# A new order for units 0 to 3, and eps carried in a column of x's rows

**Trace summary.** How to read it: one execution, slowest core, us unless ns; L and a number is a source line. 1 busy time by engine, 2 the same in 40 slices (tenths; PEclk the granted TensorE clock), 3 DMA queues, 4 the chain that set the end, 5 groups by cost and what they waited for, 6 DMA issues and landing times.

```text
span 658.5 us, 10999 instructions; the slowest of 8 cores (655.1 to 658.5 us)
## 1 busy us (share of the span) xinstructions
PE 629.5 (96%) x3180; PEld 297.5 (45%) x3180; DVE 344.6 (52%) x590; ACT 345.8 (53%) x582; POOL 269.5 (41%) x322
## 2 busy tenths in 40 slices
PE   5899889999999999999999999999999999999993
PEld 4365434444444444444444444444444444444441
DVE  3477787544444555454445544454445444454554
ACT  4678634655554555555554555555555344444452
POOL 2157234533554336423653336323653236422443
PEclk8999989999999999999999999999999999999998
DMA  8999975743353455543354345554233222242122
GB/s 243 325 322 316 243 202 155 236 116 92 97 161 88 120 129 160 128 129 104 75 159 105 104 128 160 129 128 128 80 103 91 60 70 88 81 112 67 64 97 96
DMA packets 73129, 90.43 MB, mean 137 GB/s; under 512 B 52704, under 2 KB 53728, under 8 KB 73072
## 3 DMA queue, kind: packets, MB, share of 16 engines
q1 hardware_dynamic: 22288, 75.31, 34.3%
q10 hardware_dynamic: 49632, 12.33, 11.7%
q0 software_dynamic: 1152, 2.10, 1.9%
HBM read 62.02 MB, written 17.48 MB: 121 GB/s over the span
## 4 chain that ended last, share of the span: by engine, by line
PE 86%; DVE 4%; DMA 4%; issue 2%; ACT 2%; DVEq 0%; POOLq 0%; POOL 0%; SPq 0%; ACTq 0%
PE PB L426 45%; PE PB L520 17%; PE PB L513 17%; PE PB L528 4%; DMA xn<-xs 2%; DMA xn<-xp 1%; PE PB L478 1%; DMA hbT<-hb 1%; PE TR L454 1%; PE PB L488 1%; DVE wgb L1072 1%; DVE tA L961 0%; DVE tA L958 0%; ACT winA L768 0%; DVE yT L1006 0%
## 5 line engine op out<-in xcount | busy, mean ns | idle before, releaser
L426 PE MATMUL PB<-hnT,winA 128*128 128x512 bf16 x992 | 225.9, 381 | 3.2 <-DVE hnT L893 2.3
L1242 POOL TENSOR_TENSOR st<-st,nh 128x1 f32<-128x1 f32 x99 | 58.0, 585 | 258.6 <-DVE st L876 126.2
L426 PEld LDWEIGHTS PB<-hnT,winA 128*128 128x128 bf16 x992 | 97.1, 98 | 120.7 <-issue 6.6
L520 PE MATMUL PB<-wgb,hbT 128*128 128x512 bf16 x528 | 119.5, 379 | 2.4 <-DVE hbT L902 1.8
L426 PE MATMUL PB<-hnT,winB 128*128 128x512 bf16 x512 | 117.3, 382 | 0.0
L513 PE MATMUL PB<-woutb,yT 128*128 128x512 bf16 x512 | 115.7, 379 | 1.3 <-DVE yT L1006 1.2
L1326 POOL TENSOR_TENSOR xo<-xo,th 128x1024 f32<-128x1024 f32 x32 | 75.3, 2353 | 26.7 <-DVE th L916 26.7
L520 PEld LDWEIGHTS PB<-wgb,hbT 128*128 128x128 bf16 x528 | 51.3, 98 | 65.5 <-issue 4.7
L909 DVE TENSOR_TENSOR xo<-PB,xo 128x512 f32<-128x512 f32 x66 | 45.5, 691 | 62.0 <-PE PB L513 62.0
L513 PEld LDWEIGHTS PB<-woutb,yT 128*128 128x128 bf16 x512 | 49.9, 98 | 62.0 <-issue 1.9
L426 PEld LDWEIGHTS PB<-hnT,winB 128*128 128x128 bf16 x512 | 50.4, 99 | 60.6 <-issue 1.6
(11 more groups left out here) (125 smaller groups left out, 601.3 us busy)
## 6 DMA issues: line engine op xcount, KB each, us to landing
xn<-xp SPq DMA_DIRECT2D x32, 512.0 KB, 6.1
xo<-xp SPq DMA_DIRECT2D x32, 512.0 KB, 3.7
yp<-xo SPq DMA_DIRECT2D x31, 512.0 KB, 3.1
xo<-w_in SPq DMA_DIRECT2D x9, 512.0 KB, 12.8
pin<-ppT SPq DMA_DIRECT2D x8, 512.0 KB, 5.4
yT<-w_in SPq DMA_DIRECT2D x6, 512.0 KB, 10.8
xo<-w_gate SPq DMA_DIRECT2D x4, 512.0 KB, 15.2
woutb<-w_out POOLq DMA_DIRECT2D x8, 256.0 KB, 18.7
```

What stands on the lines that cost most here:

```text
L426: mm = e.matmul(dst[:, 0:n], lhsT=wts[:, c, k, r * 128:(r + 1) * 128], rhs=src[:, k, 0:n], start=(k == 0), stop=(k == 7))
L520: mm = e.matmul(b[:, :], lhsT=hbT[:, k, :], rhs=wgb[:, k, hf * 512:(hf + 1) * 512], start=(k == 0), stop=(k == 7))
L1242: e.tensor_tensor(out=col, in0=col, in1=nh[:, :], op=ALU.pow).then_inc(done, 1)
```

**Starting point.**

| | us |
|---|---|
| median of 3 runs | 662.46 (lowest 661.89) |
| the profiled execution's own time | 660.08 |
| its span (slowest core) | 658.5 |
| PE busy | 629.5 (96%) |
| DVE busy, ACT busy, POOL busy | 344.6, 345.8, 269.5 |
| chain that ended last: PE | 86% |

**Computes.**

```python
hn = rmsnorm(h, g_mix); proj = hn @ w_in            # h*rsqrt(mean(h*h)+EPS)*g, EPS = 1e-6
hA, bA, cA, zA, vB, zB = split(proj)                # six parts of 512
u = cA * hA;  yA = bA * conv3(u) * silu(zA)         # 3-tap causal convolution, with history
yB = (pool_w @ (window_mean(vB) - vB)) * pool_scale * silu(zB)   # windows 2, 4, 8, 16
h = h + concat(yA, yB) @ w_out
h = h + (p @ w_ple) * sigmoid(rmsnorm(h, g_ple) @ w_ple_gate)
y = rmsnorm(h, g_final)                             # and the new conv and pooling states
```

**Patch.** Three things change together. Each row of x in the staging tiles is given four more columns, filled once with 0.032 = 32 sqrt(1e-6); the squares read 1025 columns with a scale of 1/32 (2/32 for the gate's norm), so that the sum is mean plus eps, and the `stat` steps on VectorE are gone: GpSimd's power follows ScalarE's square directly. The order of the work in and around units 0 to 3 is changed on every engine, and the issue of the w_out load moves behind two more powers. w_ple is no longer staged and converted by VectorE: it is loaded by GpSimd's queue straight to bf16, and the factor of 0.5 goes to p.

```diff
 # tensor program
-            def proj(dst, wts, c, r, src, n, done):
+            def proj(dst, wts, c, r, src, n, done, landing=False):
                 for k in range(8):
+                    if landing and k % 2 == 0:
+                        wait_converted(e, ("in", c, k // 2))
...
                     if n == 0:
                         proj_as_landed(n)
                     else:
-                        if n < 4:
-                            for st in range(4):
-                                wait_converted(e, ("in", c, st))
-                        proj(take("A", n, 0), winA, c, 0, src, 512, pe_a)
+                        proj(take("A", n, 0), winA, c, 0, src, 512, pe_a, n < 4)
...
-                    if n in (2, 3):
-                        n_transposes(2 * n + 1)
+                    if n == 3:
+                        n_transposes(7)
...
+                if n == 2:
+                    n_transposes(5)
...
                 if n == 0:
                     proj(take("B", n, 0), winB, c, 0, src, 512, pe_b)
+                    proj(take("B", n, 1), winB, c, 1, src, 512, pe_b)
                     n_transposes(S0)
-                    proj(take("B", n, 1), winB, c, 1, src, 512, pe_b)
...
-                if n in (2, 3):
-                    n_transposes(2 * n + 2)
+                if n == 3:
+                    n_transposes(8)
...
                     proj(take("B", n, 0), winB, c, 0, src, 512, pe_b)
                     proj(take("B", n, 1), winB, c, 1, src, 512, pe_b)
+                    if n == 2:
+                        n_transposes(6)
 # scalar program
-                e.activation(out=junk, in_=xn[:, q % NXN, :], func=AF.Square,
+                e.activation(out=junk, in_=xne[:, q % NXN, 0:D + 1], func=AF.Square, scale=1.0 / 32.0,
                              accum_out=st1[:, q:q + 1]).then_inc(a_sq1, 1)
...
 # vector program (all stat1, stat2 and stat3 are gone)
-            stat1(S0)
             u_mul(0)
             convert_in(("in", 1, 0))
             convert_in(("in", 1, 1))
             copy_hnT(S0)
...
-            stat1(8)
             convert_gate(0)
             convert_gate(1)
-            stat1(9)
             halo_u(3)
             u_mul_s(3)
             taps(3)
+            copy_hnT(8)
             b_mul(3)
             mix_b(2)
-            copy_hnT(8)
...
+            convert_gate(2)
+            convert_gate(3)
             for n in range(4, NU):
...
-                if n == 5:
-                    e.wait_ge(g_st, 2)
-                    e.wait_ge(v_spl, 4)
-                    for k in (0, 1):
-                        convert(("ple", k), wpb[:, k, :], 0.5)
...
 # GpSimd program
             def pow1(q):
-                power(v_s1, q + 1, st1[:, q:q + 1], g_p1)
+                power(a_sq1, q + 1, st1[:, q:q + 1], g_p1)
...
+            e.memset(xne[:, :, D:DE], 0.032).then_inc(g_eps, 1)
+            e.memset(xoe[:, :, D:DE], 0.032).then_inc(g_eps, 1)
...
             v_hist(1)
+            mix_a(2)
+            pow1(7)
+            mix_a_s(2)
+            pow1(8)
+            v_hist(2)
+            pow1(9)
 
             e.wait_ge(a_sq1, 4)
             e.wait_ge(a_hsq, 1)
             for k in range(8):
                 e.dma_start(out=woutb[:, k, :], in_=w_out[k * 128:(k + 1) * 128, :]).then_inc(d_wo, 16)
-            pow1(7)
-            mix_a(2)
-            mix_a_s(2)
-            pow1(8)
-            v_hist(2)
-            pow1(9)
             mix_a(3)
             mix_a_s(3)
             v_hist(3)
             states_of_sample()
+
+            e.wait_ge(v_spl, 4)
+            e.wait_ge(g_st, 2)
+            for k in range(2):
+                e.dma_start(out=wpb[:, k, :], in_=w_ple[k * 128:(k + 1) * 128, :]).then_inc(d_wp, 16)
 # SyncE's loads
             load_in(0, 1, 6)
+            load_xn(4)
             load_stage(("pool", 0))
             e.dma_start(out=icnt[:], in_=icnt_in).then_inc(d_icnt, 16)
             e.dma_start(out=cch[:], in_=caches).then_inc(d_cch, 16)
-            load_xn(4)
...
             load_xn(7)
+            load_xn(8)
             load_stage(("gate", 0))
-            load_xn(8)
```

More of the change, by code:

```diff
@@ L60, in sem @@
             return es.enter_context(nc.semaphore(name))
-        xn = sb("xn", [128, NXN, D], F32)
-        xo = sb("xo", [128, NXO, D], F32)
+        DE = D + 4
+        xne = sb("xn", [128, NXN, DE], F32)
+        xoe = sb("xo", [128, NXO, DE], F32)
+        xn, xo = xne[:, :, 0:D], xoe[:, :, 0:D]
         pin = sb("pin", [128, 2, 512], F32)
@@ L75, in build @@
         nh = sb("nh", [128, 1], F32)
-        hn = [sb(f"hn{i}", [128, D], BF16) for i in range(2)]
+        hne = [sb(f"hn{i}", [128, DE], BF16) for i in range(2)]
+        hn = [h[:, 0:D] for h in hne]
         hb = sb("hb", [128, D], BF16)
@@ L87, in build @@
         pT = [pT2[:, 0:2, :], pT2[:, 2:4, :]]
-        th = sb("th0", [128, D], F32)
+        the = sb("th0", [128, DE], F32)
+        th = the[:, 0:D]
         USA = pT2[:, :, :].bitcast(F32).rearrange("p k n -> p (k n)")[:, 0:544].rearrange("p (s t) -> p s t", s=16)
@@ L131, in build @@
         d_p, d_prm, d_idb, d_halo, d_cch, d_wo = sem("d_p"), sem("d_prm"), sem("d_idb"), sem("d_halo"), sem("d_caches"), sem("d_wout")
+        d_wp = sem("d_wple")
         d_gfin, d_icnt = sem("d_gfin"), sem("d_icnt")
@@ L143, in build @@
         a_sq3, a_th = sem("a_sq3"), sem("a_tanh")
-        v_hst, v_hT, v_hu, v_hn = sem("v_halost"), sem("v_haloT"), sem("v_halou"), sem("v_hn1")
+        v_hT, v_hu, v_hn = sem("v_haloT"), sem("v_halou"), sem("v_hn1")
         a_warm = sem("a_warm")
@@ L147, in build @@
         v_s, v_t16, v_pl, v_m = sem("v_sum"), sem("v_t16"), sem("v_pooled"), sem("v_mixB")
-        v_s1, v_s2, v_s3 = sem("v_st1"), sem("v_st2"), sem("v_st3")
+        v_s3 = sem("v_st3")
         v_nT, v_oT = sem("v_hnT"), sem("v_hbT")
         v_add, v_gp, v_fin = sem("v_add"), sem("v_gateple"), sem("v_fin")
-        v_addl, v_s3a = sem("v_addlast"), sem("v_st3a")
+        v_addl = sem("v_addlast")
+        g_eps = sem("g_eps")
         g_nh, g_hpw, g_pT = sem("g_nh"), sem("g_halopow"), sem("g_pT")
@@ L238, in build @@
         first += [("in", c, s) for c in range(1, 4) for s in range(6)]
-        rest = [("gate", k) for k in range(8)] + [("ple", k) for k in range(2)]
-        rest_views = [V_XO + 2, V_XO + 3, V_YT[0], V_YT[1], V_GFIN, V_TH, V_XO + 1, V_XO + 2, V_XO + 3, V_GFIN]
+        rest = [("gate", k) for k in range(8)]
+        rest_views = [V_XO + 2, V_XO + 3, V_YT[0], V_YT[1], V_GFIN, V_TH, V_XO + 1, V_XO + 2]
         stages = first + rest
@@ L337, in build @@
                     use_bank(("B", n, 0), (a_v, n + 1))
+                    use_bank(("B", n, 1), (a_zb, n + 1))
                     use_tr(("N", S0), (v_nT, S0 + 1))
-                    use_bank(("B", n, 1), (a_zb, n + 1))
                 if n in tr_at and not n_by_dma(tr_at[n]):
                     use_tr(("N", tr_at[n]), (v_nT, tr_at[n] + 1))
-                if n in (2, 3):
-                    use_tr(("N", 2 * n + 1), (v_nT, 2 * n + 2))
+                if n == 3:
+                    use_tr(("N", 7), (v_nT, 8))
             elif n in w_at:
@@ L365, in build @@
                 use_bank(("A", n, 3), (v_y, n + 1))
+            if n == 2:
+                use_tr(("N", 5), (v_nT, 6))
             if n < 4:
@@ L370, in build @@
                 use_bank(("M", n - 1), (v_m, n))
-            if n in (2, 3):
-                use_tr(("N", 2 * n + 2), (v_nT, 2 * n + 3))
+            if n == 3:
+                use_tr(("N", 8), (v_nT, 9))
             if 0 < n < NU:
@@ L378, in build @@
                 use_bank(("B", n, 1), (a_zb, n + 1))
+                if n == 2:
+                    use_tr(("N", 6), (v_nT, 7))
             if n <= NU and n in w_at and not o_by_dma(w_at[n]):
@@ L545, in ple @@
                 if q == 0:
-                    wait_converted(e, ("ple", 0))
-                    wait_converted(e, ("ple", 1))
+                    e.wait_ge(d_wp, 16 * 2)
                 for hf in range(2):
@@ L619, in scalar_program @@
         def scalar_program(e):
+            wjunk = woutb[:, :, :].rearrange("p k n -> p (k n)")
             def square1(q):
@@ L622, in square1 @@
                 if q < 4:
-                    junk = woutb[:, q, :]
+                    junk = wjunk[:, q * DE:q * DE + D + 1]
                 else:
-                    junk = hn[q % 2][:, :]
+                    junk = hne[q % 2][:, 0:D + 1]
                     wait_hn_free(e, q)
                     e.wait_ge(pe_th, 1)
-                e.activation(out=junk, in_=xn[:, q % NXN, :], func=AF.Square,
+                e.activation(out=junk, in_=xne[:, q % NXN, 0:D + 1], func=AF.Square, scale=1.0 / 32.0,
                              accum_out=st1[:, q:q + 1]).then_inc(a_sq1, 1)
@@ L664, in square2 @@
                     e.wait_ge(a_sq3, q)
-                e.activation(out=th[:, :], in_=xo[:, q % NXO, :], func=AF.Square,
```

(112 more changed lines are left out.)

14 lines of the change are left out of this document (removed).

**Predicted.** The prediction took TensorE to bound the kernel, busy for 629.5 of 658.5 us. Gains of 3 us in unit 0 and 3 ahead of unit 4, less 2 for w_out, gave a 4 us gain: 658.5 us, range 653.5 to 663.0.

**Outcome.** The edit cost 1.1% of the run time.

The changed kernel is slower: 669.1 and 669.6 us against 661.9 to 662.5 us before, a ratio of 1.0108 (95% interval 1.0078 to 1.0137), some 7 us. The profiled execution took 669.09 us, with a span of 667.5 us on its slowest core, core 2; the cores' spans run from 659.2 to 667.5 us, where before they ran from 655.1 to 658.5.

The account below looks back on a forecast made before the run.

Parts of the forecast that it names:

- the term for w_out: Loads of w_out, issued behind block 9's power, land around 90 us; TensorE wants them by 88: 2 us charged for a wait.
- 6 us of gains: Before w_out: 3 us counted in unit 0 and another 3 us ahead of unit 4.
- strongest way to the other side: w_out lands only at 97 us or later, TensorE waits 9 us and restarts slowly: 666 us.
- The gain in unit 0: Sample rows loaded earlier, second B projection ahead of the transposes: TensorE's wait for the normed rows is filled, 3 us gained.
- The exposed copy: In unit 0, the copy out of PSUM now stands exposed instead of the filled wait: 0.6 us and its latency.
- The gain ahead of unit 4: VectorE's copy moves before a product and a mix, ending TensorE's 2.30 us idle and 1.7 us of slowness: 3 us counted.
- VectorE's steps: From about 102 us on, removing them is worth next to nothing, since VectorE is only half busy.

**Why the prediction was wrong.**

**The main cause.** The loads of w_out are issued too late. GpSimd issues them behind three more powers (not two, as the change was described), two mixes and a history copy, at 80.4 us on the slowest core where they were issued at about 60. The last of the eight lands at 100.1 us, and TensorE, which was done with the products ahead at 94 us and needs all eight, idles 6.37 us and then runs sixteen products in 6.26 us instead of 3.61. With the issue put back to its old place and all else of the change kept, the kernel took 1.0023 of the time before (1.0004 to 1.0042) instead of 1.0108; with the issue moved alone, in the kernel before, it took 1.0078 (1.0052 to 1.0103). The place of one block of loads is worth 5 to 6 us in both orders.

**The step that failed: the term for w_out.** The prediction charged 2 us for it against 6 us of gains. It had the mechanism, and had named it as its strongest way to the other side (landing at 97 us or later, a wait of 9 us, 666 us); the term was mis-sized. On the slowest core it measured 9.0 us, 6.37 of wait and 2.65 of slow products; over the eight cores 5.0 us of wait and 1.7 of slow products on average. Three sizes went wrong in it:

- The issue was put at 75 to 80 us, since the power of block 9 would no longer wait for VectorE's step (the 2.67 us in front of it). That wait was misread: VectorE itself stood there for ScalarE's square of block 9, which ended at 78.6 us, and only the last 0.4 us were its own step. In the changed kernel the square ended at 78.1 us on the same core and at 78.8 on the slowest, and the issue began at 77.4 to 81.7 us over the eight cores.
- The landing was put at around 90 us, 10 to 15 us behind the first issue, and no row was given for it. It came 16.6 to 19.7 us behind it, at 94.7 to 100.1 us: w_out alone filled the DMA engines, 1.85 MB written in 13.5 us on the slowest core. The kernel before had 31.5 us from its first issue to its last landing on core 7.
- The clock was left out: behind the wait, seven of the eight cores lost 1.3 to 2.9 us to products at a lower speed.

**The gain in unit 0 came in part.** The wait for the sample block went as foretold. The exposed copy was taken at 0.6 us and a latency; TensorE idled 0.9 to 2.5 us for it. On core 7 VectorE began it 0.9 us after the transposes were done, behind two conversions of w_in that stand ahead of it in its list, and the sample block's products began 2.0 us earlier (31.59 us for 33.62), not 3.

**The gain ahead of unit 4 came, but was spent earlier.** The copy no longer holds TensorE there, and the sixteen products take 3.62 us instead of 5.30. But the new order has waits of its own in units 1 and 2, 1.7 to 1.9 us for VectorE's pooled values (a conversion of 1.1 us now stands right ahead of them, and one of 3.0 us was moved nearer) and 2.2 to 2.4 us for block 5, whose power stands behind 3.6 us of window sums in GpSimd's list; and one of 1.1 to 1.2 us in unit 4, for pooled values again. On core 7 the first two products of unit 4 ended at 87.49 us where they had ended at 89.33, 1.8 us of the 6 that were counted. By the time that TensorE came to w_out, 0.9 us were left on the average of the eight cores (from 4.0 us sooner to 1.6 us later). The prediction read the waits that the change takes away, and not those that its order makes.

**A faster start had little room.** This the prediction missed: it had TensorE want w_out at 88 us, and even with its early issue w_out landed at 90.4 to 93.2 us over the eight cores of the kernel before, where TensorE began with it at 92.3 to 95.0. In the runs in which TensorE waited for w_out with its early issue, be that at 58 or at 65 us, it could begin at 89.8 us at the earliest and mostly at 91 to 94 us. With the issue put back and block 5's power moved ahead, TensorE was ready at 88.0 to 90.5 us and waited 3.4 to 4.6 us. With the eps column alone in the old order it came 3.9 us sooner to unit 4 on core 7, waited 1.2 to 3.7 us for w_out, and the time stayed the same (0.9997, 0.9985 to 1.0009). So most of a gain of 6 us ahead of w_out could not be had without an earlier w_out. What would bring it earlier is not settled: holding two other loads of 0.5 MB each until w_out had landed moved it by 0.8 us, but one of the two had landed behind it anyway.

**VectorE's steps.** That they are worth next to nothing after 102 us was right: VectorE lost 16 us of work, and the eps column alone left the time unchanged. It was not wholly free there: it made the transposes of hb slower, as the last section tells.

**What stays open.** With w_out put back the whole change is still at 1.0023, some 1.7 us above the eps column alone, a difference at the edge of the noise. The new waits in units 1 and 2, VectorE's last product before w_out (1.3 us on most cores) and the later transposes are all in that trace; they were not told apart.

**What to carry to other kernels.**

A load's issue is an instruction in some engine's list, and everything ahead of it there is its earliest time: when a list is reordered for compute, look first where the DMA issues went, follow all that stands ahead of them, and count from the last issue to the landing at the rate that the engines give in that stretch. Before counting a gain from a shorter chain, look for the next thing that the consumer needs at its end, and how long it has been there: here w_out landed only 1 to 3 us before TensorE began with it, so a faster order of the units alone could win little more. When a row shows an engine waiting for a small step, look what that step was waiting for before counting the wait as its price. And allow for slow products behind a wait of several microseconds: here seven of eight cores had them, at a cost of 1.3 to 2.9 us each.

**What the runs showed of the hardware.**

The eps column, which takes VectorE's small steps away, made the transposes of hb by DMA slower in the steady part, in all six kernels that have it: a median of 4.3 to 4.6 us from issue to landing, against 3.1 in the two without it. The store of y now comes closer behind the transpose. Issues in the kernel before (core 4), and in the changed one (core 2):

```profile
377.01 1.25 ACTq L658 DMA_TRANSPOSE hbT<-hb  x1
377.03 1.28 DVE L939 SCALAR_TENSOR_TENSOR xo<-xo,st,gfin_sb 128x1024 f32<-128x1024 f32 x1 [0.81 <-POOL st L1242]
378.42 0.34 SPq L1450 DMA_DIRECT2D yp<-xo  x1
```

```profile
365.47 1.27 DVE L941 SCALAR_TENSOR_TENSOR xo<-xo,st,gfin_sb 128x1024 f32<-128x1024 f32 x1
366.40 3.21 ACTq L671 DMA_TRANSPOSE hbT<-hb  x1
366.81 0.34 SPq L1436 DMA_DIRECT2D yp<-xo  x1
...
373.23 3.61 PE L531 MATMUL PB<-wgb,hbT 128*128 128x512 bf16 x16 [1.57 <-DMA hbT<-hb]
```

The store follows the transpose by 0.4 us where it followed by 1.4, and the store itself lands in 3.4 to 3.9 us where it took 2.8 to 3.1. Mostly the added microsecond is hidden; where an issue takes 3.2 us besides, TensorE waits, 0 to 2.4 us in all on a core of the changed kernel and 0 to 0.5 before. That the store is what slows the transpose is the likely reading, and was not tried apart; the rows that the store reads have also become wider, 1028 columns for 1024.

On GpSimd, the copy of p to bf16 with the factor of 0.5 took 2.78 us (128x1024), where the plain copy had taken 1.04; what that costs the kernel was not tried apart.
